# Down projections of a two-layer trunk as seven products of quarter blocks in place of eight

### What is the reference?

```python
def sq_relu_mlp(h, w_up, w_down):
    u = jax.nn.relu(h @ w_up)
    return (u * u) @ w_down
...
    f = sq_relu_mlp(rms_norm(x, p['norm_ffn_pre'][layer]), p['w_up'][layer], p['w_down'][layer])
    x = x + rms_norm(f, p['norm_ffn_post'][layer])
```

### What was edited?

Both down projections take the form of the up pairs. The eight outputs go in four pairs (`DN_PAIRS`); for each pair and each of the four blocks of 8 input chunks (16 groups a layer) there are the seven quarter products, and each product accumulates in its own bank over the four groups of a pair. In the last two groups of a layer only the five products that the first token half needs run at first; P5 and P3 of both groups come at the end. The order of products is P1, P2, P5, P6, P7, P4, P3 everywhere, in up pairs too. There is one buffer of weight sums, with the fourth sum made apart, and another small place for the next to last group. The sums of the inputs of the down projection (`inner_sum`) are made on VectorE in up pairs 7 to 12, after the last pair, and in the first down groups; they lie in the arena where the first keys of layer 1 were loaded, and in `hs`. These keys and the value weights are loaded when the first output of the next projection is done. ScalarE squares each finished pair at once; in layer order `down_outputs` and `down_pairs` stand for `closing`. Sums of up products are made in place in `U`. The weights are laid out in memory in the new order.

The diff, cut to its core (old lines left out where the listing above has them):

```diff
+DN_PAIRS = KD // 2
+GROUPS = UP_PAIRS + 4 * DN_PAIRS
 P1, P2, P6, P3, P4, P5, P7 = range(7)
+ALL_SEVEN = (P1, P2, P5, P6, P7, P4, P3)
+EARLY_FIVE = (P1, P2, P6, P7, P4)
+TURNS = [(g, ALL_SEVEN if g < GROUPS - 2 else EARLY_FIVE) for g in range(GROUPS)]
+TURNS += [(GROUPS - 2, (P5,)), (GROUPS - 1, (P5,)), (GROUPS - 2, (P3,)), (GROUPS - 1, (P3,))]
+PRODUCTS = [(g, which) for g, turn in TURNS for which in turn]
+DONE = {key: i + 1 for i, key in enumerate(PRODUCTS)}
+MERGES = 5 * (UP_PAIRS + DN_PAIRS - 1) + 7
...
+        SCALED_AT = [(), (), (0, 1), (2, 3)] + [(j,) for j in range(4, UP_PAIRS)]
+        SPLIT = [2, 0, 2, 0]
...
-            sp.wait_ge(w_used, G_DN0 + 1)
+            sp.wait_ge(w_used, G_C + 1)
+            sp.dma_start(wvc, w_v_c).then_inc(wv_landed, 16)
             load_batch(sp, (0, 2), 0, 0, USES0)
-            sp.wait_ge(w_used, G_C)
-            sp.dma_start(wvc, w_v_c).then_inc(wv_landed, 16)
...
-            stream(G_OUT0, G_DN0 + RING + 1)
+            stream(G_OUT0, G_C + RING + 1)
             load_batch(pool, (1, 3), 0, 0, USES0)
-            stream(G_DN0 + RING + 1, G_OUT1 + RING)
...
+            def product(layer, i, which, start=True, stop=True, free=0, inside=None):
+
+                g = (G_UP0, G_UP1)[layer] + 2 + 2 * i
+                first, second = wring[:, g % RING], wring[:, (g + 1) % RING]
+                s_1, s_2, s_4 = s1_s2_s4(i)
+                if i < UP_PAIRS:
+                    x, t, t4 = hs, (tc[:, 0], tc[:, 1], tc[:, 2]), tc[:, 3]
+                else:
+                    b = (i - UP_PAIRS) % 4
+                    x, t4 = U[:, KD * b:KD * (b + 1)], du4[b]
+                    t = (du[b][:, 0], du[b][:, 1], quad(x, 0, 1))
+                    if i < UP_PAIRS + 4 and which in (P1, P5, P6, P7, P4):
+                        if which == P1:
+                            pe.wait_ge(relu_sq, N_UP * layer + KD * (b + 1))
+                        else:
+                            pe.wait_ge(u_sums, 16 * layer + U_SUMS[b, {P5: 1, P6: 2, P7: 3, P4: 4}[which]])
+                w, y = {P1: (first[:, 0:4], quad(x, 0, 0)), P2: (first[:, 4:8], quad(x, 1, 0)), P5: (s_1, t[0]),
+                        P6: (s_2, t[1]), P7: (second[:, 0:4], t[2]), P4: (second[:, 4:8], t4),
+                        P3: (s_4, quad(x, 1, 1))}[which]
+                if which in (P5, P6, P7, P3):
+                    pe.wait_ge(w_sums, 4 * (GROUPS * layer + i) + {P5: 1, P6: 2, P7: 3, P3: 4}[which])
                 for k in range(4):
...
+                    mm = pe.matmul(banks[:, which], w[:, k], y[:, k], start=(start and k == 0), stop=(stop and k == 3))
+                    if k == 0 and free:
+                        mm.then_inc(w_used, free)
+                    if k == 1 and inside:
+                        inside()
+                mm.then_inc(prod, 1)
...
+            def down(layer):
+
+                c = 2 * layer + 1
+                for q in range(DN_PAIRS):
+                    n = layer * (UP_PAIRS + DN_PAIRS) + UP_PAIRS + q
+                    m = layer * MERGES + 5 * (UP_PAIRS + q)
+                    for b in range(4):
+                        i = UP_PAIRS + 4 * q + b
+                        weights_there(layer, i)
+                        for which in ALL_SEVEN if i < GROUPS - 2 else EARLY_FIVE:
+                            if b == 0:
+                                if which == P1:
+                                    pe.wait_ge(kept_1, n)
+                                if which == P2:
+                                    pe.wait_ge(merged, m - 1)
+                                if which == P4:
+                                    pe.wait_ge(merged, m)
+                            if i == GROUPS - 1 and which == P1:
+                                pe.wait_ge(w_sums, 4 * (GROUPS * layer + i))
+                            product(layer, i, which, b == 0, b == 3, 2 if which == P3 or (i == GROUPS - 1 and which == P1) else 0)
+                for which in (P5, P3):
+                    for b in range(2, 4):
+                        if which == P5 and b == 3:
+                            pe.wait_ge(w_sums, 4 * GROUPS * (layer + 1))
+                        late = which == P5 and b == 3
+                        product(layer, GROUPS - 4 + b, which, False, b == 3, 2 if late else 0, (lambda: half_stats(c, 0)) if late else None)
...
+                for q in range(DN_PAIRS):
+                    i = UP_PAIRS + 4 * q + 3
+                    act.wait_ge(prod, len(PRODUCTS) * layer + DONE[i, P1])
+                    act.activation(down_slots(q)[0], banks[:, P1], ACT.Copy).then_inc(kept_1, 1)
+                    if q < DN_PAIRS - 1:
+                        act.wait_ge(merged, m0 + 5 * q + 5)
+                        if q:
+                            act.wait_ge(dsq_used, 3 * layer + q)
+                        act.activation(sqs, fb[:, 2 * q:2 * q + 2], ACT.Square).then_inc(dsq_ready, 1)
+                act.wait_ge(merged, m0 + 5 * (DN_PAIRS - 1) + 4)
+                act.activation(thalf(U[:, 0:2], 0), thalf(fb[:, 6:8], 0), ACT.Square).then_inc(dsq_ready, 1)
+                factor(c, 0)
+                if c < 3:
+                    gained(c, 0, 0, 4)
+                act.wait_ge(merged, m0 + 5 * (DN_PAIRS - 1) + 7)
+                act.activation(thalf(U[:, 0:2], 1), thalf(fb[:, 6:8], 1), ACT.Square).then_inc(dsq_ready, 1)
+                if c < 3:
+                    gained(c, 0, 4, KD)
...
+                g = (G_UP0, G_UP1)[layer] + 2 + 2 * i
+                first, second = wring[:, g % RING], wring[:, (g + 1) % RING]
+                s_1, s_2, s_4 = s1_s2_s4(i)
+                for n in range(2):
+                    dve.wait_ge(w_landed[(g + n) % RING], 16 * ((g + n) // RING + 1))
+                dve.tensor_tensor(s_1, second[:, 0:4], second[:, 4:8], ALU.add).then_inc(w_sums, 1)
+                dve.drain()
+                dve.tensor_tensor(s_2, s_1, first[:, 0:4], ALU.subtract).then_inc(w_sums, 1)
+                dve.tensor_tensor(second[:, 0:4], first[:, 0:4], second[:, 0:4], ALU.subtract).then_inc(w_sums, 1)
+                dve.drain()
...
+                    c_11, mid, c_22 = up_slots(j)
+                    dve.wait_ge(kept_1, layer * (UP_PAIRS + DN_PAIRS) + j + 1)
                     for m in SCALED_AT[j]:
                         scale_pair(layer, o0, m)
-                    dve.wait_ge(prod, 7 * n + 6)
-                    dve.tensor_tensor(two(out[:, 1]), part_c[:, 1:2].broadcast_to([P, 2, TH]), banks[:, P4:P5 + 1], ALU.add).then_inc(merged, 1)
-                    dve.wait_ge(prod, 7 * n + 7)
-                    dve.tensor_tensor(out[:, 0, TH:T], part_c[:, 0], banks[:, P3], ALU.add).then_inc(merged, 1)
+                    if 7 <= j < 13:
+                        inner_sum(layer, (j - 7) // 3, (1, 3, 2)[(j - 7) % 3])
+                    done(layer, j, P6)
+                    dve.tensor_tensor(c_22, c_11, banks[:, P6], ALU.add).then_inc(merged, 1)
+                    dve.drain()
+                    dve.tensor_tensor(c_11, c_11, banks[:, P2], ALU.add).then_inc(merged, 1)
+                    three_sums(layer, j + 1)
+                    done(layer, j, P7)
+                    dve.tensor_tensor(mid, c_22.unsqueeze(1).broadcast_to([P, 2, TH]), banks[:, P5:P7 + 1], ALU.add).then_inc(merged, 1)
+                    dve.drain()
+                    dve.tensor_tensor(c_22, mid[:, 1], banks[:, P5], ALU.add).then_inc(merged, 1)
+                    dve.drain()
+                    done(layer, j, P3)
+                    dve.tensor_tensor(mid, mid, banks[:, P3:P4 + 1], ALU.add).then_inc(merged, 1)
+                    fourth_sum(layer, j + 1)
                     dve.drain()
...
+                inner_sum(layer, 0, 4)
...
+            def inner_sum(layer, b, n):
+
+                x = U[:, KD * b:KD * (b + 1)]
+                b11, b12, b21, b22 = quad(x, 0, 0), quad(x, 0, 1), quad(x, 1, 0), quad(x, 1, 1)
+                if n == 1:
+                    dve.wait_ge(relu_sq, N_UP * layer + KD * (b + 1))
+                    dve.tensor_tensor(du[b][:, 0], b12, b11, ALU.subtract).then_inc(u_sums, 1)
+                if n == 3:
+                    dve.tensor_tensor(b12, b22, b12, ALU.subtract).then_inc(u_sums, 1)
+                if n == 2:
+                    dve.tensor_tensor(du[b][:, 1], b12, b11, ALU.add).then_inc(u_sums, 1)
+                if n == 4:
+                    dve.tensor_tensor(du4[b], b21, du[b][:, 1], ALU.subtract).then_inc(u_sums, 1)
+                dve.drain()
...
+            def down_pairs(layer):
+
+                c = 2 * layer + 1
+                for q in range(DN_PAIRS):
+                    c_11, mid, c_22 = down_slots(q)
+                    for b in range(4):
+                        i = UP_PAIRS + 4 * q + b
+                        if (q, b) == (0, 1):
+                            inner_sum(layer, 1, 4)
+                        if q == 0 and b in (1, 2):
+                            for n in (1, 3, 2, 4):
```

(97 more changed lines are left out.)

146 lines of the change are left out of this document (64 added, 82 removed).

### Where does the old version spend its time?

The page is one execution under the profiler, slowest core; times in us unless marked ns, Lnnn a source line. Parts: engine busy times, 40 slices in busy tenths (PEclk is TensorE's granted clock), DMA queues, the critical chain, the costliest instruction groups (busy, mean ns, idle before and its releaser), DMA issues.

```text
span 2014.6 us, 31827 instructions
## 1 busy us (share of the span) xinstructions
PE 1866.8 (93%) x11006; PEld 1352.2 (67%) x11006; DVE 862.9 (43%) x1871; ACT 444.0 (22%) x846; POOL 267.6 (13%) x482
## 2 busy tenths in 40 slices
PE   7899978888699999999999998898799999999997
PEld 5477534654576777777777773455576777777775
DVE  2488887587505544500002421677506545300003
ACT  2301135466314011100002200444513110100000
POOL 3002221222200000010000000233200000000000
PEclk9999988999899999999999999899999999999998
DMA  5421084898721222242212210999611222212121
GB/s 175 141 79 42 27 320 146 326 339 282 278 77 62 69 78 84 82 148 65 72 64 94 72 63 13 333 375 367 225 57 54 78 84 74 82 64 71 65 69 62
DMA packets 96723, 264.89 MB, mean 131 GB/s; under 512 B 13713, under 2 KB 22162, under 8 KB 95954
## 3 DMA queue, kind: packets, MB, share of 16 engines
q0 software_dynamic: 46560, 167.80, 23.5%
q1 hardware_dynamic: 45746, 88.83, 12.7%
q10 hardware_dynamic: 4288, 6.51, 1.0%
HBM read 255.27 MB, written 7.82 MB: 131 GB/s over the span
## 4 chain that ended last, share of the span: by engine, by line
PE 70%; DVE 14%; DMA 4%; issue 3%; ACT 3%; DVEq 3%; ACTq 2%; SPq 1%; POOLq 0%; POOL 0%
PE ps L535 30%; PE ps L584 17%; PE ps L550 5%; DVE arena L1793 5%; DMA arena<-in_kv_c 3%; PE ps L620 3%; PE ps L678 2%; DVE arena L1592 1%; DMA arena<-in_kv_ab 1%; PE ps L872 1%; ACTq L371 1%; PE ps L817 1%; PE ps L915 1%; PE ps L662 1%; DVEq L1596 1%
## 5 line engine op out<-in xcount | busy, mean ns | idle before, releaser
L535 PE MATMUL ps<-arena,wring 128*128 128x288 f32 x1792 | 435.1, 406 | 1.1 <-DVE arena L1693 1.1
L535 PEld LDWEIGHTS ps<-arena,wring 128*128 128x128 f32 x1792 | 340.3, 190 | 95.9 <-DVE arena L1693 2.0
L535 PE MATMUL ps<-hs,wring 128*128 128x288 f32 x1280 | 318.3, 410 | 5.8 <-DVE hs L1561 2.6
L535 PEld LDWEIGHTS ps<-hs,wring 128*128 128x128 f32 x1280 | 245.4, 192 | 75.4 <-issue 7.1
L458 POOL DMA_DIRECT2D wring<-in_weights x170 | 90.3, 531 | 1225.9 <-PE ps L535 731.0
L1572 DVE TENSOR_TENSOR norm<-norm 128x576 f32<-128x576 f32 x22 | 16.7, 758 | 434.6 <-ACT norm L1176 434.6
L1176 ACT ACTIVATE norm<-ps 128x576 f32<-128x576 f32 x26 | 16.9, 650 | 518.2 <-PE ps L535 518.2
L584 PE MATMUL ps<-hs,wring 128*128 128x288 f32 x480 | 126.2, 406 | 0.0
L584 PE MATMUL ps<-arena,wring 128*128 128x288 f32 x480 | 126.2, 406 | 0.0
L584 PE MATMUL ps<-arena 128*128 128x288 f32 x480 | 121.3, 406 | 0.0
L584 PEld LDWEIGHTS ps<-hs,wring 128*128 128x128 f32 x480 | 91.2, 190 | 25.2
(11 more groups left out here) (292 smaller groups left out, 2387.8 us busy)
## 6 DMA issues: line engine op xcount, KB each, us to landing
wring<-in_weights POOLq DMA_DIRECT2D x174, 512.0 KB, 3.7
arena<-in_kv_ab SPq DMA_DIRECT2D x128, 320.0 KB, 5.5
arena<-in_kv_ab POOLq DMA_DIRECT2D x128, 320.0 KB, 6.6
arena<-in_kv_c SPq DMA_DIRECT2D x128, 256.0 KB, 4.9
arena<-in_kv_c POOLq DMA_DIRECT2D x128, 256.0 KB, 5.7
arena<-in_w_v_ab SPq DMA_DIRECT2D x1, 2560.0 KB, 10.4
xs<-in_x_t SPq DMA_DIRECT2D x4, 576.0 KB, 6.8
out_y_t<-xs SPq DMA_DIRECT2D x8, 288.0 KB, 2.3
```

The source lines that it names most:

```text
L535: mm = pe.matmul(out[:, h * 512:h * 512 + TH], wring[:, slot, k], inp[:, b * KD + k, h * TH:(h + 1) * TH], start=(b == 0 and k == 0), stop ...
```

### How fast was the old version?

| | us |
|---|---|
| median of 3 runs (2008.1 to 2022.18) | 2016.49 |
| the profiled execution | 2016.29 |
| its span, first to last instruction | 2014.6 |
| layer 0: up pairs, from 647.7 to | 852.8 |
| layer 0: down projection, from 853.3 to | 1102.2 |
| layer 1: up pairs, from 1546.0 to | 1750.9 |
| layer 1: down projection, from 1751.3 to | 2000.4 |

### What happened to the run time?

New time over old: 0.973, so faster.

The changed kernel takes 1959.45 us (median of 4 runs, 1956.41 to 1967.29), the kernel before 2015.5 in the same comparison: a ratio of 0.973, 95% interval 0.968 to 0.977. The forecast was 1963, a ratio of 0.974. The profiled execution took 1967.29 us, its span is 1965.3.

What follows compares the result with a forecast made beforehand. In the long stages only the number of matmuls on TensorE sets the time. Terms -26.5 - 27.0 - 1.1 + 1.5 = -53.1 us from 2016.3 gave 1963 us, ratio 0.974, range 1953 to 1978.

Steps and rivals of the forecast that it cites:

- The products: Down projections: 448 matmuls in place of 512, 217.3 us, removing 31.0 us a layer, 62.1 us in all.
- What hides beside them: Up and down groups of 13.58 us: weight sums, merges, input sums and weight loads all fit without delaying PE.
- P2's slack: Up pairs: the fourth merge ends at 12.5 us, P2 is due at 15.5; slack 3 us, thinnest on VectorE.
- Rival 1: VectorE a little late in all 32 new groups, 0.55 us each: 17.6 us, total 1981; chance 0.10.
- The end: Down projection ends, where the change gives back 8.6 us: net gain 26.5 us in layer 0, 27.0 in layer 1.
- E: End of the last P4 in a down projection, forecast 209.5 us after its start; end steps are timed from it.
- Rival 2: Joint better than laid out, clock and order cost nothing: full 62.1 + 1.1 us gained, 1953; chance 0.04.
- TensorE's clock: Stall after layer 0's down projection: one clock fall priced at 1.5 us, between 0 and 6.
- Rival 3: Down stages: bank changes and waits keep TensorE's clock down; 2072 us at a quarter of the time; chance 0.03.
- Transfers: Layer 1's first keys and value weights load later: cost 0, or up to 5 us once if block 5's slack goes.
- rival 4: Moved transfers collide with the next projection's weight stream, or layer 1's attention waits for keys: +5 to 15 us; chance 0.08.
- the joints: Up to down in both layers: the 0.55 us wait for the last merge goes, -1.1 us in all.

Runs made afterwards that it cites:

- the eight products: Changed kernel with P4's products run twice in each down group, so 512 matmuls a layer as before: 2025.0 us, ratio 1.0045 to the kernel before.
- the two doses: Changed kernel with VectorE making the first weight sum of every group three times (1962.53 us), then six times (1997.8 us).

### Why was the prediction right, step by step?

- *The products.* 448 matmuls at 0.2425 us a record: 217.3 us forecast; a piece of 388.97 us over 1,604 records shows the pace, and the eight products bring back 62.1 us. This is the whole gain.
- *What hides beside them.* P2's slack was named as the thinnest and put at 3 us; the two doses show it between 1.6 and 3.9, and the second places it at 3.0 (3.8 added, 0.8 lost), at the very instruction that was named. The 0.8 us a pair had been worked out from the 12.34 of the changed kernel's profile, not from the forecast. Rival 1 (VectorE late in each group) is refuted.
- *The end.* E + 30.0 and E + 26.7 were forecast, E + 29.88 and E + 26.53 measured. In layer 0 the steps agree one by one. In layer 1 the agreement to 0.2 us is in part luck: the second half's blocks came 0.65 us late (E + 16.0 against 15.35), 0.57 of it in the one statistics matmul before them, which took 1.32 us, and the last transfer took 2.6 us where the forecast carried over 3.4 from the kernel before. The shorter transfer shows in every profile of the changed kernel and its variants (2.6 to 2.7) and the longer one in all five with the down projections of before (3.4 to 3.6); no run shows why. With the products in plain order the same chain gives the 4.5 us a layer that were measured (4.7 and 4.6 expected). Rival 2, an end without cost, is refuted by the eight products: 0.45% above the kernel before, some 9 us (0.24% to 0.66%), where 8.6 less 1.1 were counted.
- *TensorE's clock.* The term that was most off: 1.5 us for a fall in the stall behind layer 0. The clock stood at 1.00 from 1066.0 to 1095.4, and the term is 0. In layer 1 it fell behind the products (0.73 in the mean of the end), for which the forecast had no term; a single statistics matmul pays for it, 1.32 us in place of 0.75 after PE had been idle for 4.92. Rival 3, seven banks in turn that bring the clock down, is refuted: 1.00 in the up and down stages of every profile of the change. The rule of the Trainium skill (TensorE: Matmul & The Clock Gate, section on psum-queue depth-cycling) found no case here: the trace shows the banks in turn without a pause between them, so the pauses that the rule speaks of never arose and the rule itself was not put to the test.
- *Transfers.* Forecast 0, measured 0 with the move alone, and 0 when made four outputs later: rival 4 has nothing for it but the open 2.8 us.
- *The sum.* 53.1 forecast, 55.3 in the four stretches; of the 2.2 between them 1.5 are the clock term, 0.3 the joints and the rest the two ends. The joints gave 0.7 us each and not 0.55: the 0.55 is the idle time behind the modelled end of the last matmul, while by the pace of starts the first down product of the kernel before came 853.32 - 850.67 - 1.94 = 0.7 us late. The medians differ by 56 us, and by 52 for the second run of the changed kernel beside other runs of the kernel before (2016.6 and 1964.5); they can't tell 53 from 55, and that the first comparison lies on the far side of the forecast is within their spread.

### What carries over to other kernels?

Where one engine runs without a gap at an even pace, a change to its count of instructions can be priced to the microsecond, and all the care belongs to the joints: lay out the last steps engine by engine in their queue order, since a merge that is ready waits behind normalization that was queued first. The slack of a neighbour is measured by giving it more work in two doses; the second should show not only a loss but the forecast instruction and size. And compare stretches inside the profiles when a difference is smaller than the runs' spread, but only stretches that repeat: here the down projections with their ends agreed to 0.1 us between profiles of one kernel, and the attention stretch differed by up to 6. Ask of an end that came out right whether its steps did too: layer 1's was right by two misses of opposite sign.

### What did the runs show that was not expected?

The attention stretch of one and the same program took 236.4 and 241.2 us in two executions, a third of the 13.6 us by which these two executions differ as a whole, and its PE time differs with it. And two more statistics matmuls (1.73 us) in place of two 288-column adds on VectorE (1.0 us) shorten the end of layer 1 by 1.6 us: what they save is not the work but the place in VectorE's queue.
